# Norms, turns and router of a fused transformer kernel by tile of 128 tokens; stage tables loaded a stage earlier

### What is the reference?

```python
def layer_norm(x, gain, bias):
    mu = jnp.mean(x, -1, keepdims=True)
    var = jnp.mean(jnp.square(x - mu), -1, keepdims=True)
    return (x - mu) * lax.rsqrt(var + LN_EPS) * gain + bias

def rmsnorm(x, w):
    return x * lax.rsqrt(jnp.mean(x * x, -1, keepdims=True) + EPS) * w

def hierarchical_moe(x, ...):                      # 4 groups x 8 experts, top 2 of the best group
    coarse = xt @ w_coarse + b_coarse
    p_group, g_idx = lax.top_k(jax.nn.softmax(coarse, axis=-1), 1)
    fine = (xt @ w_fine + b_fine).reshape(T, N_GROUPS, EXPERTS_PER_GROUP)
    top_val, top_idx = lax.top_k(jnp.take_along_axis(fine, g_idx[:, :, None], axis=1)[:, 0], TOP_K)
    gate = jax.nn.softmax(top_val, axis=-1) * p_group
    ...                                            # sort tokens by expert, silu(gate) * up, down
    return jax.ops.segment_sum(ys, tok, num_segments=T)

for layer in range(2):                             # first block
    mix = even_mixer(x, ...) if layer == 0 else fourier_mixer(x, ...)
    x = layer_norm(ALPHA * x + mix, ln1_gain[layer], ln1_bias[layer])
    x = layer_norm(ALPHA * x + hierarchical_moe(x, ...), ln2_gain[layer], ln2_bias[layer])
# second block
h = rmsnorm(x, norm_mix_w)
x = x + jnp.concatenate([y_na, y_ml, y_gd], -1) @ w_out
x = x + memory_cross_attention(rmsnorm(x, norm_xa_w), rmsnorm(mem, norm_mem_w), w_xq, w_xkv, w_xo)
h = rmsnorm(x, norm_ffn_w)
x = x + jnp.square(jax.nn.relu(h @ w_ff1)) @ w_ff2
out = rmsnorm(x, norm_out_w)
```

### What does the change do?

VectorE now treats each tile of 128 tokens by itself: add a product, take its statistics, and after the second half normalise the tile and signal it. TensorE turns a tile as it is signalled, and in the two mixers of the first block multiplies it by the router's weights at once. The Fourier mixer's first product takes the tiles in turn. After the second layer's experts both norms are done tile by tile. The rank product becomes two wide matmuls, the slots of both choices are worked out together, and the gates and the list of extra jobs come after the slots. Tables, gains and `mem` are loaded a stage earlier; the queries of the cross attention come ahead of its keys; some barriers go. The diff, cut to its core:

```diff
+def dve_stats(E, x, t, h):
+    E.link(E.eng.bn_stats(E.K.lnst[:, t, 6 * h:6 * h + 6], x[:, t, WT * h:WT * h + WT]))
+def dve_layer_norm_tile(E, x, gain, bias, t):
+    v, st = E.eng, E.K.lnst
+    E.link(v.bn_aggr(st[:, t, 12:14], st[:, t, 0:12]))
+    E.link(v.tensor_scalar(st[:, t, 13:14], st[:, t, 13:14], LN_EPS, None, ALU.add))
+    dve_rsqrt(E, st[:, t, 14:15], st[:, t, 13:14], st[:, t, 15:16])
+    E.link(v.scalar_tensor_tensor(x[:, t, :], x[:, t, :], st[:, t, 12:13], gain, ALU.subtract, ALU.mult))
+    E.link(v.scalar_tensor_tensor(x[:, t, :], x[:, t, :], st[:, t, 14:15], bias, ALU.mult, ALU.add))
+def dve_rms_norm_tile(E, dst, x, gain, t):
+    v, st = E.eng, E.K.lnst
+    E.link(v.bn_aggr(st[:, t, 12:14], st[:, t, 0:12]))
+    mean, square = st[:, t, 12:13], st[:, t, 13:14]
+    E.link(v.tensor_tensor(mean, mean, mean, ALU.mult))
+    E.link(v.scalar_tensor_tensor(square, square, EPS, mean, ALU.add, ALU.add))
+    dve_rsqrt(E, st[:, t, 14:15], square, st[:, t, 15:16])
+    E.link(v.scalar_tensor_tensor(dst[:, t, :], x[:, t, :], st[:, t, 14:15], gain, ALU.mult, ALU.mult))
+def dve_residual_norm(E, x, scale, norm_tile):
+    v = E.eng
+    for h in range(2):
+        for t in range(T):
+            n = E.take()
+            E.wait_filled(n)
+            part = x[:, t, WT * h:WT * h + WT]
+            E.evacuated(v.scalar_tensor_tensor(part, part, scale, E.bank(n), ALU.mult, ALU.add), n)
+            E.wait_evacuated(n, n + 1)
+            dve_stats(E, x, t, h)
+            if h == 1:
+                norm_tile(t)
+                v.nop().then_inc(E.K.norm_done, 1)
+def tile_tasks(src, t):
+    return [[src[:, t, P * k:P * k + P] for k in range(4 * g, 4 * g + 4)] for g in range(2)]
+def tile_out(dst, t):
+    who = ("act", "dve") if t == T - 1 else ("act", "act")
+    return [(dst[:, 4 * g:4 * g + 4, P * t:P * t + P], lambda b: b.rearrange("p (k s) -> p k s", k=4), who[g]) for g in range(2)]
+def pe_turn_tile(E, src, norm, t):
+    E.eng.wait_ge(E.K.norm_done, T * (norm - 1) + t + 1)
+    pe_transposes(E, tile_tasks(src, t))
+def turn_tiles_out(E):
+    for t in range(T):
+        copy_out(E, tile_out(E.K.xT, t))
...
+def mixer_end_pe(E, mix, layer):
+    K, pe = E.K, E.eng
     n0 = E.n
     if mix is not None:
         pe_transposes(E, xt_tasks(mix))
         E.wait_evacuated(n0, E.n)
     pe_linear(E, K.xT, [512] * 2)
...
+    m = K.moe
+    turned = []
+    def router(t):
+        E.wait_evacuated(turned[t], turned[t] + 2)
+        for k in range(KD):
+            mm = pe.matmul(E.bank(n)[:, 36 * t:36 * t + 36], K.xT[:, k, P * t:P * t + P], m.wr[:, k, :],
+                           start=(k == 0), stop=(k == KD - 1))
+        return mm
+    for t in range(T):
+        turned.append(E.n)
+        pe_turn_tile(E, K.x, 2 * layer + 1, t)
+        if t == 1:
+            n = E.take()
+            E.wait_bank(n)
+            pe.wait_ge(K.moe_loaded, 16 * K.MOE_DMAS[layer])
+            router(0)
+        if t >= 1:
+            mm = router(t)
+    E.filled(mm, n)
+    E.phase()
+def router_turn_out(E):
+    for t in range(T):
+        copy_out(E, tile_out(E.K.xT, t))
+        if t == 1:
+            n = E.take()
+    return n
...
-    n0 = E.n
-    residual_out(E, K.x, 2, ALPHA)
-    E.wait_evacuated(n0, E.n)
     E.eng.wait_ge(K.gains_loaded, 16 * 2 * (2 * layer + 1))
-    dve_layer_norm(E, K.x, K.gains[:, 0, :], K.gains[:, 1, :], K.lnst)
-    E.eng.drain().then_inc(K.norm_done, 1)
-    copy_out(E, xt_out(K.xT))
+    dve_residual_norm(E, K.x, ALPHA, lambda t: dve_layer_norm_tile(E, K.x, K.gains[:, 0, :], K.gains[:, 1, :], t))
+    K.router_bank = router_turn_out(E)
...
     pe.wait_ge(K.sequence_loaded, 16)
-    pe.wait_ge(K.norm_done, 2)
     n0 = E.n
...
+    for t in range(T):
+        pe.wait_ge(K.norm_done, T + t + 1)
+        for k in range(KD):
+            n = n0 + k
+            if t == 0:
+                E.wait_bank(E.take())
             mm = pe.matmul(E.bank(n), K.x[:, t, P * k:P * k + P], m.sequence[:, t, :], start=(t == 0), stop=(t == T - 1))
-        E.filled(mm, n)
+            if t == T - 1:
+                E.filled(mm, n)
     pe.wait_ge(K.fourier_loaded, 16)
     n1 = E.n
...
-    pe.wait_ge(K.moe_loaded, 16 * K.MOE_DMAS * (layer + 1))
-    n = E.take()
-    E.wait_bank(n)
...
     pe.wait_ge(K.choices_ready, layer + 1)
     n = E.take()
     E.wait_bank(n)
-    for t in range(T):
-        for u in range(t + 1):
-            pe.matmul(E.bank(n)[:, NE * t:NE * t + NE], K.before if u == t else K.ones, m.A[:, u, :],
-                      start=(u == 0), stop=(u == t))
-    for u in range(T):
-        mm = pe.matmul(E.bank(n)[:, NE * T:NE * T + NE], K.ones, m.A[:, u, :], start=(u == 0), stop=(u == T - 1))
+    pe.matmul(E.bank(n)[:, 0:5 * NE], K.ones, m.pf.rearrange("p a e -> p (a e)"), start=True, stop=False)
+    mm = pe.matmul(E.bank(n)[:, 0:T * NE], K.before, m.A.rearrange("p a e -> p (a e)"), start=False, stop=True)
     E.filled(mm, n)
...
+    L(v.tensor_tensor(m.mk, m.iotag.unsqueeze(1).to_broadcast([P, T, NE]), c(0).unsqueeze(2).to_broadcast([P, T, NE]), ALU.is_equal))
+    L(v.tensor_scalar(m.mk, m.mk, -NEG, NEG, ALU.mult, ALU.add))
+    v.wait_ge(K.router_dve, 2 * layer + 1)
+    L(v.tensor_tensor(m.fm, m.lg[:, :, NG:], m.mk, ALU.add))
+    for t in range(T):
+        ins = v.max(m.mx[:, t, :], m.fm[:, t, :])
     L(ins)
+    for t in range(T):
+        ins = v.max_index(m.ix.bitcast(U32)[:, t, :], m.mx[:, t, :], m.fm[:, t, :])
+    L(ins)
+    v.tensor_tensor(c(3), m.mx[:, :, 1], m.mx[:, :, 0], ALU.subtract).then_inc(K.router_dve, 1)
+    L(v.tensor_copy(e2, m.ix.bitcast(U32)[:, :, 0:2].rearrange("p t k -> p k t")))
+    L(v.tensor_tensor(one8, m.iota.unsqueeze(1).to_broadcast([P, 2 * T, NE]), wide(flat(e2)), ALU.is_equal))
+    L(v.tensor_tensor(m.A, m.one[:, 0], m.one[:, 1], ALU.add))
+    L(v.tensor_copy(m.pf[:, 1, :], m.A[:, 0, :]))
+    L(v.tensor_tensor(m.pf[:, 2, :], m.pf[:, 1, :], m.A[:, 1, :], ALU.add))
+    L(v.tensor_tensor(m.pf[:, 3, :], m.pf[:, 2, :], m.A[:, 2, :], ALU.add))
+    v.tensor_tensor(m.pf[:, 4, :], m.pf[:, 3, :], m.A[:, 3, :], ALU.add).then_inc(K.choices_ready, 1)
+    n = E.take()
+    E.wait_filled(n)
+    E.evacuated(v.tensor_copy(m.rk, E.bank(n)[:, 0:5 * NE].rearrange("p (a e) -> p a e", a=5)), n)
+    E.wait_evacuated(n, n + 1)
+    L(v.tensor_tensor(m.held, m.rk[:, T, :].unsqueeze(2).to_broadcast([P, NE, 7]), m.over.unsqueeze(1).to_broadcast([P, NE, 7]), ALU.is_gt))
+    L(v.reduce_sum(m.extra, m.held, AX))
+    L(v.tensor_tensor_scan(m.ovend, m.extra, m.zero, 0.0, ALU.add, ALU.add))
+    v.tensor_tensor(m.tmp, m.rk[:, 0:T, :].unsqueeze(1).to_broadcast([P, 2, T, NE]), m.one, ALU.mult)
+    L(v.tensor_tensor(m.ov, m.ovend, m.extra, ALU.subtract))
+    L(v.reduce_sum(flat(r2), tmp8, AX))
+    v.tensor_tensor(tmp8, m.ov.unsqueeze(1).to_broadcast([P, 2 * T, NE]), one8, ALU.mult)
+    L(v.tensor_tensor(m.pick, flat(r2).unsqueeze(2).to_broadcast([P, 2 * T, 7]), m.steps.unsqueeze(1).to_broadcast([P, 2 * T, 7]), ALU.is_gt))
+    v.reduce_sum(flat(o2), tmp8, AX)
+    v.tensor_scalar(nz2, r2, SB - 0.5, None, ALU.is_gt)
+    L(v.reduce_sum(flat(ch2), m.pick, AX))
+    L(v.tensor_tensor(o2, o2, ch2, ALU.add))
+    L(v.tensor_tensor(o2, o2, e2, ALU.subtract))
+    v.scalar_tensor_tensor(u2, ch2, -float(SB), r2, ALU.mult, ALU.add)
+    L(v.scalar_tensor_tensor(o2, o2, NE - 1.0, nz2, ALU.add, ALU.mult))
+    L(v.tensor_tensor(o2, o2, e2, ALU.add))
+    L(v.scalar_tensor_tensor(o2, o2, float(SB), u2, ALU.mult, ALU.add))
+    v.tensor_copy(m.slot.bitcast(I32), o2).then_inc(K.slots_ready, 1)
     v.wait_ge(K.router_act, 2 * layer + 1)
     L(v.reduce_sum(c(1), m.cp[:, :, 0:NG], AX))
     L(v.reciprocal(c(1), c(1)))
...
-    v.drain().then_inc(K.slots_ready, 1)
+    v.drain().then_inc(K.jobs_ready, 1)
...
+    v.wait_ge(K.gains_loaded, 16 * 2 * (2 * layer + 2))
+    if layer == 1:
+        v.wait_ge(K.near_gain_loaded, 16)
     for t in range(T):
         v.wait_ge(K.y_gathered[t], 32 * (layer + 1))
         for k in range(2):
             L(v.scalar_tensor_tensor(K.x[:, t, :], m.g[:, k, t, :], m.c[:, 6 + k, t:t + 1], K.x[:, t, :], ALU.mult, ALU.add))
-    v.wait_ge(K.gains_loaded, 16 * 2 * (2 * layer + 2))
-    dve_layer_norm(E, K.x, K.gains[:, 0, :], K.gains[:, 1, :], K.lnst)
-    v.drain().then_inc(K.norm_done, 1)
-def pool_moe(E, layer):
+        for h in range(2):
+            dve_stats(E, K.x, t, h)
+        dve_layer_norm_tile(E, K.x, K.gains[:, 0, :], K.gains[:, 1, :], t)
+        if layer == 0:
+            v.nop().then_inc(K.norm_done, 1)
+            continue
+        for h in range(2):
+            dve_stats(E, K.x, t, h)
+        dve_rms_norm_tile(E, m.hn, K.x, m.near_gain, t)
+        v.nop().then_inc(K.norm_done, T + 1 if t == 0 else 1)
+    if layer == 1:
+        turn_tiles_out(E)
...
+def load_router(E, layer):
     K, m, g = E.K, E.K.moe, E.eng
...
-    g.dma_start(m.iota, K.d.c_iota).then_inc(K.moe_loaded, 16)
```

(184 more changed lines are left out.)

25 lines of the change are left out of this document (2 added, 23 removed).

### What does the profiler show before the change?

One profiled execution on the slowest core, in us unless ns is written; L12 is line 12 of the kernel. 1 busy time (PEld: TensorE's weight loads), 2 busy tenths in 40 slices (PEclk: granted clock), 3 DMA queues, 4 the chain that ended last, 5 costly groups with the idle time before them and its releaser, 6 DMA issues.

```text
span 3381.2 us, 25578 instructions
## 1 busy us (share of the span) xinstructions
PE 2622.9 (78%) x9948; PEld 1388.3 (41%) x9948; DVE 852.0 (25%) x1855; ACT 373.8 (11%) x744; POOL 141.5 (4%) x258
## 2 busy tenths in 40 slices
PE   7958648878856648878855997776998699799997
PEld 3436333223223333222222654436894445344443
DVE  0075221111113221111115414455532212200002
ACT  0014101000000101000000402021110001000000
POOL 1000000000000000000001000103110000000000
PEclk9978859899887859898887995787887899899999
DMA  9300239999991239999994020002112220122220
GB/s 374 136 25 3 93 125 428 428 428 428 428 374 48 92 122 428 428 428 429 428 375 99 27 71 0 14 1 59 40 30 100 100 92 33 63 75 75 75 75 25
DMA packets 135332, 600.02 MB, mean 177 GB/s; under 512 B 27003, under 2 KB 49674, under 8 KB 110543
## 3 DMA queue, kind: packets, MB, share of 16 engines
q1 hardware_dynamic: 108832, 503.10, 37.1%
q10 hardware_dynamic: 14703, 55.84, 4.2%
q0 software_dynamic: 11712, 39.90, 3.8%
HBM read 542.41 MB, written 56.40 MB: 177 GB/s over the span
## 4 chain that ended last, share of the span: by engine, by line
PE 62%; DMA 21%; DVE 11%; issue 2%; POOL 2%; ACT 1%; SPq 0%; POOLq 0%; ACTq 0%; DVEq 0%; PEldq 0%
PE products L209 16%; PE products L2267 9%; DMA arena<-in_expert_w_down_dram 9%; DMA ring<-in_expert_w_up_dram 8%; PE products L2374 7%; PE products L848 6%; PE products L867 4%; PE products L161 3%; PE products L1754 2%; PE products L361 1%; PE products L344 1%; PE products L1823 1%; PE products L1568 1%; PE products L1844 1%; PE products L741 1%
## 5 line engine op out<-in xcount | busy, mean ns | idle before, releaser
L209 PE MATMUL products<-ring,xT 128*128 128x512 f32 (+4 forms) x1344 | 523.1, 551 | 26.1 <-DVEq L135 19.0
L209 PEld LDWEIGHTS products<-ring,xT 128*128 128x128 f32 x1344 | 248.3, 193 | 298.2 <-issue 277.3
L848 PE MATMUL products<-arena 128*64 128x512 f32 x992 | 281.5, 714 | 94.8 <-issue 89.6
L848 PE MATMUL products<-ring,arena 128*64 128x512 f32 x1056 | 258.9, 633 | 58.2 <-DMA ring<-in_expert_w_up_dram 31.1
L2267 PE MATMUL products<-xT,ring 128*128 128x512 f32 x640 | 277.0, 593 | 4.4 <-DVE xT L176 2.3
L161 PE MATMUL products<-ident,arena 128*128 128x128 f32 (+2 forms) x660 | 103.3, 325 | 186.1 <-DVEq L2128 62.3
L867 PE MATMUL products<-ring,arena 128*64 128x512 f32 x480 | 215.2, 602 | 34.7 <-DMA arena<-in_expert_w_down_dram 34.7
L867 PE MATMUL products<-arena 128*64 128x512 f32 x544 | 229.4, 600 | 2.4 <-ACT arena L1071 2.4
L1224 DVE TENSOR_TENSOR arena<-arena,products 64x512 f32<-64x512 f32 x64 | 66.5, 1039 | 649.4 <-ACT arena L1060 649.4
L2374 PE MATMUL products<-ring,arena 128*128 128x512 f32 x512 | 223.5, 597 | 2.9 <-DVE arena L2408 2.3
L848 PEld LDWEIGHTS products<-arena 128*64 128x64 f32 x992 | 93.8, 164 | 253.5 <-issue 253.5
(11 more groups left out here) (378 smaller groups left out, 2567.2 us busy)
## 6 DMA issues: line engine op xcount, KB each, us to landing
ring<-in_expert_w_gate_dram SPq DMA_DIRECT2D x34, 2048.0 KB, 18.6
arena<-in_expert_w_down_dram SPq DMA_DIRECT2D x34, 2048.0 KB, 23.7
ring<-in_expert_w_up_dram SPq DMA_DIRECT2D x32, 2048.0 KB, 23.3
arena<-in_expert_w_up_dram SPq DMA_DIRECT2D x32, 2048.0 KB, 18.8
arena<-in_expert_w_gate_dram SPq DMA_DIRECT2D x30, 2048.0 KB, 13.8
ring<-in_expert_w_down_dram SPq DMA_DIRECT2D x30, 2048.0 KB, 19.4
ring<-in_w_ff_dram SPq DMA_DIRECT2D x16, 2048.0 KB, 8.1
arena<-slot_rows ACTq DMA_DIRECT2D x32, 512.0 KB, 10.3
```

What stands on the lines that cost most here:

```text
L209: mm = E.eng.matmul(E.bank(n)[:, 0:width], xT[:, k, P * t:P * t + P], w[:, k, 0:width], start=(k == 0), stop=(k == KD - 1))
L848: out.append(E.eng.matmul(bank[SB * i:SB * i + SB, :], m.xsT[:, k, SB * u:SB * u + SB], w[:, k, :], start=(k == 0), stop=(k == KD - 1)))
```

### What were the times without the change?

| | |
|---|---|
| time, median of three runs | 3391.67 us (3377.82 to 3392.55) |
| the profiled execution's own time, and its span | 3382.99 us, 3381.2 us |
| TensorE busy / VectorE / ScalarE / GpSimd | 2622.9 / 852.0 / 373.8 / 141.5 us |
| mean granted TensorE clock | 0.86 |
| chain that ended last, by engine | PE 62%, DMA 21%, DVE 11% |

### Did it help?

Faster: a run takes 5.1% less time than it did.

The changed kernel takes 3215.6 us (median; 3214.8 to 3221.6) against 3391.4 us, a ratio of 0.949 with a 95% interval of 0.947 to 0.952: 176 us less. The two profiled executions lie closer, at 3221.6 and 3383.0 us: 161 us apart, and what is read from the traces adds up to that.

What follows compares the result with a forecast made beforehand. Seven stretches, 391.3 us with TensorE busy for 73.12, were taken as bound by one chain through VectorE, GpSimd's loads and TensorE. Savings 88 + 30 + 22 - 9 + 26 + 22 + 11 = 190 us gave 3201 us, range 3178 to 3234.

Steps and rivals of the forecast that it cites:

- The norm by tile takes 12 us off: Layer 0's mixer end: the four-tile norm becomes one tile's, about 6 us instead of 18.
- the table load 15: Layer 0's mixer end: the table load of 14.58 us leaves the chain.
- the router products follow warm: Mixer end: the 13.86 us of router products follow TensorE's linear warm and take about half.
- logits 14 us behind the last product: Mixer ends: logits 14 us behind the last product instead of 58; 44 us saved, twice, 88.
- Wider rank products and both slots at once: Router: two wide rank products and slots for both choices together save about 15 us per layer, 30.
- The scatter keeps its length: Scatter ahead of the experts: length taken as unchanged, with no term in the sum.
- Behind layer 0's experts the norm hides three quarters of the first Fourier product: Behind layer 0's experts: three quarters of the first Fourier product run hidden by the norm, 22 us saved.
- Behind layer 1's experts a loss of 9: Two norms by tile, 55 us in all, no shorter than now; bias rows come later: 9 us lost.
- Entries of cross attention and feed-forward: Cross attention's entry loses its 10.00 us load, mem's norm and a late turn: 26 us; feed-forward's entry saves 22.
- the end 11: End of the kernel: 11 us saved.
- The rival: Whole kernel: without pauses TensorE gets less clock, its 2.6 ms busy grow 8%, about 3415 us; slower had chance 0.02.

### Why was the prediction right, and where a term was off?

The forecast was 3201 us with a range of 3178 to 3234; the kernel takes 3215.6. Main cause: the time lay in seven gaps between a stage's last product and the next one's first, on one chain through VectorE, table loads and TensorE, and the change shortens that chain, most of all in the two stretches from a mixer's end to the first expert product. They went from 107.6 to 50.2 us and from 108.1 to 53.0, together 112.5 of the 161 us between the two profiled executions (the medians lie 176 apart); the expert loops behind them kept 497 us each, so all of it reached the end. TensorE's busy time fell by 11 us only.

1. *The norm by tile takes 12 us off, the table load 15, and the router products follow warm, at the clock of 1.00, in half their time: logits 14 us behind the last product.* Right: 13.3 us, against 58.5 before. With the norm of the two mixers put back to one pass, the kernel took 3273.7 us, 58 more, and its logits came after 41.1 us; with the router's tables loaded late again it took 3256.0, 40 more. In both, TensorE paused, 18 and 12 us, and its turns and router products behind the pause took nearly twice their time. Behind the pause of 18 us the granted clock was 0.50, 1.2 GHz instead of 2.4, and stayed there up to the logits: the 96 turns and router products took 21.03 us, and 11.32 us without a pause. The Trainium skill, "TensorE: Matmul & The Clock Gate", section "What's actually happening", states that the gate passes half of the pulses once the array was idle and all of them once it is busy. The traces agree: 0.50 behind the pause, 1.00 where the linear ran straight on.

2. *Wider rank products and both slots at once save 15 us a layer.* Right in the traces: 28.4 us from logits to slots before, 13.1 after. With the old router code put back into the changed kernel, though, it took 3256.4 us, 41 more instead of 30, of which 36 lie in the two stretches and 5 in a later start of the linear ahead of them. The way from logits to slots grew by 20.8 us and not by 15, because ScalarE's permuting copies (7.83 us), once hidden behind the table load, stood ahead of an exponential that the old order waits for; the later scatter gave 3 us back. What a part is worth hangs on the others: put back one at a time, the late tables, the old router code and the norm in one pass made the two stretches longer by 37, 36 and 53 us, 126 together, more than the 112.5 that they gained from all three.

3. *The scatter keeps its length* (the sum had no term for it). Missed by 3 to 4 us a layer: the last rows took 7.70 and 8.68 us to land, 4.78 before. The scatter now starts 14 us behind the barrier that also releases 6 MB of expert weights (14.5 us to land) and shares the DMA engines with them; with the old router code put back it started 20 us later, behind these loads, and took 4.77.

4. *Behind layer 0's experts the norm hides three quarters of the first Fourier product: 22 us.* It was 16.8. The hiding came as forecast: that product took 30.5 us of the way before, and 8.8 are left behind the last norm. But the first combination of expert rows began 22.9 us behind the last expert product instead of 20.2: the store of the last rows took 12.45 us on the chain instead of 9.40, with the Fourier tables (1.5 MB) now issued beside it. And each tile held VectorE for 9.2 us ahead of the next, 36.8 in all, where the one pass and its wait for the tables had taken 34.8. Both are read from the traces; no run tried them by themselves.

5. *Behind layer 1's experts a loss of 9.* This is the term that was mis-sized: the stage grew by 23.7 us. Combination and both norms by tile took 14.5 us a tile, 58.2 in all, where the forecast had 55, "no shorter than now". Before, the two passes took 46.0, with a wait of 4.35 us for a gain between them; in one pass of each in the changed kernel they took 41. The barrier behind which the bias rows are fetched stood between the two norms and now stands behind both, 61.0 us after the first combination instead of 29.0. The fetch behind it took 56 us instead of 49, beside ring loads that took 16.4 us to land instead of 7.8. So VectorE's work on the bias rows fell 56 us into the linear instead of 25, it did not empty its banks in time, and the linear stopped for 9.1 us. With both norms of this stage in one pass again the kernel took 3205.0 us, 11 less, and the stage 139.9 instead of 155.6: 16 of the 24 us are the tile order's. For the other 8 the cause stays open: the barrier still came 66 us behind the last expert product, 45.6 before, and the fetch took 54 us, but neither was tried by itself.

6. *Entries of cross attention and feed-forward 26 and 22, the end 11.* 27.5, 21.0 and 14.0. These rest on the traces alone; at the two entries 7.3 and 8.2 us lie between the last product and the next stage's first, 34.4 and 31.2 before.

The rival, a lower clock once the pauses are gone, which would have made TensorE's busy time 8% longer (a share that no row bore out), went the other way: the mean granted clock was 0.88 in the new kernel and 0.86 in the old. About 7 us of the gap between the profiled executions went the wrong way in a part where TensorE's work is unchanged, most of it at the end of layer 0's attention, which had a clock of 0.58 in this trace and 1.00 in the one before. In the four variants, in which TensorE does the same work up to there, the next linear started between 327.1 and 341.7 us, so a term under 10 us is safely read only within its stage.

### What carries over to other kernels?

Split a norm by tile where it can run under the matmul that feeds it: here each tile needed 6.4 us of VectorE against 6.9 us of TensorE for the next product, so only the last tile showed. Where VectorE alone is the chain and nothing waits for the single tile but a short turn, one wide pass is shorter (41 against 58 us for a combination and two norms). Look what a barrier that moves takes with it: loads issued behind it come later or meet others, and a copy that was hidden by a wait comes into the open when the wait goes.
